# Router in fp32 with tokens stationary, experts ranked by pair comparisons, and a re-ordered mixer and first heads

### What is the reference?

```python
def pool_branch(u, pool_w, pool_scale):      # windows 2, 4, 8, 16, one group of 128 columns each
    ...
        mean = (c - prev) / jnp.minimum(pos, float(win))[None, :, None]
        outs.append(mean - uf[..., sl])
    y = jnp.einsum('bsgc,gcd->bsgd', jnp.stack(outs, axis=2), pool_w)
    return y.reshape(bsz, seq, POOL_WIDTH) * pool_scale

def hybrid_mixer(x, w_in, ...):
    proj = x @ w_in
    ...
    return (g_ssm * y_ssm + g_pool * y_pool) @ w_out

def cross_attention(x, mem, wq, wk, wv, wo):
    ...
    scores = jnp.einsum('bshd,bmhd->bhsm', q, k) * (XHEAD_DIM ** -0.5)
    probs = jax.nn.softmax(scores.astype(jnp.float32), axis=-1)
    out = jnp.einsum('bhsm,bmhd->bshd', probs, v).reshape(bsz, seq, D_MODEL)
    return out @ wo

def moe_ffn(x, router, w1, w3, w2):
    xt = x.reshape(-1, d)
    logits = (xt @ router).astype(jnp.float32)
    top_val, top_idx = lax.top_k(logits, TOP_K)
    top_w = jax.nn.softmax(top_val, axis=-1)
    gates = jnp.sum(jax.nn.one_hot(top_idx, N_EXPERTS) * top_w[..., None], axis=1)
    out = jnp.zeros_like(xt)
    for e in range(N_EXPERTS):
        out = out + gates[:, e:e + 1] * swiglu_ffn(xt, w1[e], w3[e], w2[e])
    return out

# each sub-layer: x = layer_norm(ALPHA * x + y, g, b)
```

### Which lines change?

In layer 0 the second half of the attention values is computed before the pooling product, the state-space steps get other slots, the turned C matrices are made inside them, and the window means move from GpSimd to VectorE in one pass over all groups, as does the low part of the memory tokens. The scores and the softmax of heads 0 and 1 move between the units of the second query half. In the last layer norm before the experts VectorE takes two splits later. The router works on fp32 values, with the turned tokens stationary and the router's columns moving; each expert's logit is compared with every other one and the number that beat it is its place, with ties going to the lower number. The first selection is made straight from the ranks. The destination rows, the list of extra jobs, the gates' weights and the token numbers are worked out between the units of the first job, and this job starts when two of the four gathered pieces are copied out.

```diff
-        pair_only(("pool_mix", l))
+        if l:
+            pair_only(("pool_mix", l))
         halves("v", l, "xa_wv", D, (1,))
+        if l == 0:
+            pair_only(("pool_mix", l))
...
-        V_AT = [[6, 15, 17, 20], [0, 5, 10, 15]]
-        ROTATE_AT = [[14, 16, 19, 21], [1, 6, 11, 16]]
-        SCAN_AT = [[(15, 15), (17, 17), (20, 20), (22, 22)], [(2, 3), (7, 8), (12, 13), (17, 18)]]
-        BACK_AT = [[15, 17, 20, 22], [4, 9, 14, 19]]
-        JOIN_AT = [[16, 18, 21, 23], [5, 10, 15, 20]]
-        Y_AT = [[17, 19, 22, 23], [6, 11, 16, 21]]
+        V_AT = [[6, 10, 14, 18], [0, 5, 10, 15]]
+        ROTATE_AT = [[7, 12, 16, 20], [1, 6, 11, 16]]
+        SCAN_AT = [[(8, 8), (13, 13), (17, 17), (21, 21)], [(2, 3), (7, 8), (12, 13), (17, 18)]]
+        BACK_AT = [[9, 14, 18, 22], [4, 9, 14, 19]]
+        JOIN_AT = [[10, 15, 19, 22], [5, 10, 15, 20]]
+        Y_AT = [[12, 16, 20, 23], [6, 11, 16, 21]]
...
+                begin = gemms[("q", l, 1)]["first"]
+                splits_to(begin + 1)
                 exponent(0)
+                splits_to(begin + 2)
                 exponent(1)
+                queries(1)
...
-            act.wait_ge(ln_done, 2 * 5)
-            nc.scalar.activation(xts[:, 0, :, :], x_tok[:, :, :], ACT.Copy).then_inc(xts_hi, 1)
+            for t in range(TT):
+                act.wait_ge(ln_done, 2 * 4 + t + 1)
+                nc.scalar.activation(xts[:, 0, t, :], x_tok[:, t, :], ACT.Copy).then_inc(xts_hi, 1)
+                act.wait_ge(xt_done, 2 * 4 + t + 1)
+                count = KD if t == 0 else KD // 2
+                src = ps[:, 4 + 2 * t:6 + 2 * t, :].rearrange("p b (k t) -> p (b k) t", t=P)[:, 0:count, :]
+                nc.scalar.activation(x_turned[:, 0:count, t * P:(t + 1) * P], src, ACT.Copy).then_inc(xt_hi, 1)
             nc.scalar.activation(acc[:, :, :], x_tok[:, :, :], ACT.Copy, scale=ALPHA).then_inc(w1_free, 1)
-            act.wait_ge(scored, 1)
-            nc.scalar.activation(logits_t, ps[0:EXPERTS, 4, 0:T], ACT.Copy).then_inc(scored_out, 1)
-            warm(ACT.Exp)
-            act.wait_ge(expo_in, 1)
-            nc.scalar.activation(rs[:, 3, :], rs[:, 2, :], ACT.Exp).then_inc(expo_done, 1)
...
+            for r, i in enumerate(GATHER_ORDER):
+                tokens_out(i, r, 0)
...
+            dve.wait_ge(ms_hi, 1)
+            for h in range(2):
+                tt(ms[:, 8 + 4 * h:12 + 4 * h, :], wave[:, 2048 + 1024 * h:3072 + 1024 * h].rearrange("p (k t) -> p k t", t=T),
+                   ms[:, 4 * h:4 * h + 4, :].bitcast(F32), ALU.subtract).then_inc(ms_ready, 1)
+                next_split()
...
+            def all_window_means():
+
+                add(nc.vector.memset(sum_a[:, :, 0:PAD], 0.0))
+                add(nc.vector.memset(sum_b[:, 1:KS, 0:PAD], 0.0))
+                link(tt(sum_a[:, :, PAD:], u_pool[:, :, PAD:], u_pool[:, :, PAD - 1:PAD + T - 1], ALU.add))
+                link(tt(sum_b[:, 1:KS, PAD:], sum_a[:, 1:KS, PAD:], sum_a[:, 1:KS, PAD - 2:PAD + T - 2], ALU.add))
+                link(tt(sum_a[:, 2:KS, PAD:], sum_b[:, 2:KS, PAD:], sum_b[:, 2:KS, PAD - 4:PAD + T - 4], ALU.add))
+                link(tt(sum_b[:, 3, PAD:], sum_a[:, 3, PAD:], sum_a[:, 3, PAD - 8:PAD + T - 8], ALU.add))
+                for g in range(KS):
+                    s = (sum_a, sum_b)[g % 2]
+                    add(tt(s[:, g, PAD:2 * PAD], s[:, g, PAD:2 * PAD], inv_count[:, g, :], ALU.mult))
+                settle()
+                for g in range(KS):
+                    s, u = (sum_a, sum_b)[g % 2], u_pool[:, g, :]
+                    add(tt(u[:, PAD:2 * PAD], s[:, g, PAD:2 * PAD], u[:, PAD:2 * PAD], ALU.subtract))
+                    stt(u[:, 2 * PAD:], s[:, g, 2 * PAD:], 0.5 ** (g + 1), u[:, 2 * PAD:], ALU.mult, ALU.subtract).then_inc(pooled, 1)
+                settle()
+                dve.wait_ge(pooled, KS)
...
+                if l == 0 and i == BACK_AT[0][0]:
+                    dve.wait_ge(k0_done, 1)
+                    settle()
+                    turned_c(nc.vector, order, 0, [prod[:, 512 * k:512 * k + 512] for k in range(4)], c1_ready, lambda: None)
+                    dve.wait_ge(c1_ready, 1)
+                if l == 0 and i == WINDOWS_AT:
+                    evacuated(dve, ("in", 0, 1))
+                    dve.wait_ge(h_ready, 1)
+                    settle()
+                    all_window_means()
...
+                begin = gemms[("q", l, 1)]["first"]
+                splits_to(begin + 1)
                 maximum(0)
+                splits_to(begin + 2)
                 divide(0)
                 maximum(1)
+                splits_to(gemms[("q", l, 1)]["end"])
...
-                rest = layer_norm(3 * l + 1, [paired_source(("o", l, c), c) for c in range(2)], x_tok,
+                rest = layer_norm(3 * l + 1, [paired_source(("o", l, c), 2 * l * c) for c in range(2)], x_tok,
...
+            def lo_of_tokens(t):
+                dve.wait_ge(xts_hi, t + 1)
+                tt(xts[:, 1, t, :], x_tok[:, t, :], xts[:, 0, t, :].bitcast(F32), ALU.subtract).then_inc(xts_ready, 1)
+
+            cnt, over_, incl, pos, base_o, sel_o, one8, base_c = [ovf[:, i, :] for i in range(8)]
             dve.wait_ge(ln_done, 2 * 5)
-
-            dve.wait_ge(xts_hi, 1)
-            tt(xts[:, 1, :, :], x_tok[:, :, :], xts[:, 0, :, :].bitcast(F32), ALU.subtract).then_inc(xts_ready, 1)
-
-            nc.vector.memset(gsel_t[:, :, :], 0.0).then_inc(w3_free, 1)
-            nc.vector.memset(y_sb[:, :], 0.0).then_inc(y_ready, 1)
-            cnt, over_, incl, pos, base_o, sel_o, one8, base_c, low = [ovf[:, i, :] for i in range(9)]
+            lo_of_tokens(0)
+            add(tt(lower, iota8[:, :].unsqueeze(1).broadcast_to([P, EXPERTS, EXPERTS]),
+                   iota8[:, :].unsqueeze(2).broadcast_to([P, EXPERTS, EXPERTS]), ALU.is_lt))
+            dve.wait_ge(xt_done, 2 * 5)
+            nc.vector.tensor_copy(x_turned[:, KD // 2:KD, P:2 * P], ps[:, 7, :].rearrange("p (k t) -> p k t", t=P)).then_inc(xt_ready, 1)
+            lo_of_tokens(1)
+            splits_to(N0)
+            nc.vector.memset(gsel_t[:, 0, 0:1], 0.0).then_inc(w3_free, 1)
+            nc.vector.memset(y_sb[:, 0:1], 0.0).then_inc(y_ready, 1)
             add(nc.vector.memset(one8, 1.0))
-            add(ts(low, iota8[:, :], -8.0, None, ALU.add))
             add(ts(base_c, iota8[:, :], -128.0, 128.0 * (EXPERTS - 1), ALU.mult, ALU.add))
             dve.wait_ge(logits_done, 1)
-            link(nc.vector.tensor_copy(lg, ps[:, 5, 0:TT * EXPERTS].rearrange("p (t e) -> p t e", t=TT)))
-
-            def best(scores, m, i_, oh):
-
-                link(nc.vector.tensor_reduce(m, scores, AX_X, ALU.max))
-                link(tt(eq, scores, per_token(m), ALU.is_equal))
-                link(tt(eq, eq, per_expert(low), ALU.mult))
-                link(nc.vector.tensor_reduce(i_, eq, AX_X, ALU.min))
-                link(tt(oh, per_expert(low), per_token(i_), ALU.is_equal))
-
-            best(lg, m1, i1, oh1)
-            link(stt(lg2, oh1, -1e30, lg, ALU.mult, ALU.add))
-            best(lg2, m2, i2, oh2)
-            tt(both, oh1, oh2, ALU.add).then_inc(picked, 1)
+            link(nc.vector.tensor_copy(lg, ps[:, 0:2, 0:EXPERTS]))
+            others, own = [lg.unsqueeze(k).broadcast_to([P, TT, EXPERTS, EXPERTS]) for k in (2, 3)]
+            add(tt(beaten[:, :, :, 0, :], others, own, ALU.is_gt))
+            link(tt(beaten[:, :, :, 1, :], others, own, ALU.is_equal))
+            link(tt(beaten[:, :, :, 1, :], beaten[:, :, :, 1, :], lower.unsqueeze(1).broadcast_to([P, TT, EXPERTS, EXPERTS]), ALU.mult))
+            link(nc.vector.tensor_reduce(count, beaten.rearrange("p t e s f -> p t e (s f)"), AX_X, ALU.add))
+            ts(both, count, 2.0, None, ALU.is_lt).then_inc(picked, 1)
+            add(ts(oh1, count, 0.0, None, ALU.is_equal))
+            add(ts(oh2, count, 1.0, None, ALU.is_equal))
+            dve.wait_ge(picked, 1)
+            dve.wait_ge(ranked, 1)
+            link(nc.vector.tensor_copy(rank_all[:, :, :], ps[:, 6, 0:(TT + 1) * EXPERTS].rearrange("p (t e) -> p t e", t=TT + 1)))
+            dve.wait_ge(moe_in, 32)
+            for t in range(TT):
+                ts(sel[:, t, :], iota[:, :], rank_all[:, t, 0:1], both[:, t, 0:1], ALU.is_equal, ALU.mult).then_inc(sel_ready, 1)
+            add(tt(tmp, oh1, lg, ALU.mult))
+            link(tt(eq, oh2, lg, ALU.mult))
+            add(nc.vector.tensor_reduce(m1, tmp, AX_X, ALU.add))
+            link(nc.vector.tensor_reduce(m2, eq, AX_X, ALU.add))
             tt(diff, m2, m1, ALU.subtract).then_inc(expo_in, 1)
 
-            dve.wait_ge(ranked, 1)
...
+            def place():
+
+                rank = rank_all[:, 0:TT, :]
+                add(ts(over_, rank_all[:, TT, :], 128.0, None, ALU.is_gt))
+                add(stt(dexp, per_expert(iota8[:, :]), 128.0, rank, ALU.mult, ALU.add))
+                link(ts(hi_r, rank, 128.0, None, ALU.is_ge))
```

(148 more changed lines are left out.)

43 lines of the change are left out of this document (5 added, 38 removed).

### What does the profiler show before the change?

How to read it: one execution, slowest core, us unless ns; L and a number is a source line. 1 busy time by engine, 2 the same in 40 slices (tenths; PEclk the granted TensorE clock), 3 DMA queues, 4 the chain that set the end, 5 groups by cost and what they waited for, 6 DMA issues and landing times.

```text
span 1801.9 us, 24645 instructions
## 1 busy us (share of the span) xinstructions
PE 1726.9 (96%) x9656; PEld 1477.4 (82%) x9656; DVE 1480.6 (82%) x1662; ACT 1094.3 (61%) x1154; POOL 186.2 (10%) x224
## 2 busy tenths in 40 slices
PE   7897999999999999869999999999999999999996
PEld 7787897999999989748888888888888888888785
DVE  7988765696568777468989889989999899899898
ACT  5432443433443344428787777787777777877774
POOL 3400000793004000010000000000000000000100
PEclk9998999999999999969999999999999999999999
DMA  8442553656553456329999999999999999999995
GB/s 307 135 164 75 171 188 94 239 178 194 183 171 118 129 176 220 97 94 338 368 374 360 376 379 364 358 382 374 365 365 377 375 359 371 379 374 357 394 373 218
DMA packets 171355, 491.72 MB, mean 273 GB/s; under 512 B 15088, under 2 KB 17152, under 8 KB 171104
## 3 DMA queue, kind: packets, MB, share of 16 engines
q1 hardware_dynamic: 165200, 468.25, 71.9%
q0 software_dynamic: 5616, 19.73, 2.9%
q10 hardware_dynamic: 416, 2.10, 0.3%
HBM read 484.25 MB, written 5.77 MB: 272 GB/s over the span
## 4 chain that ended last, share of the span: by engine, by line
PE 86%; DVE 9%; ACT 2%; issue 1%; DMA 1%; SPq 0%; DVEq 0%; ACTq 0%
PE ps L1890 34%; PE ps L1895 17%; PE ps L1522 6%; PE ps L1527 6%; PE ps L1523 6%; PE ps L1540 3%; PE ps L1541 3%; PE ps L1545 3%; DVE w_lo L827 2%; PE ps L1880 1%; PE ps L1615 1%; PE ps L1749 1%; PE ps L1633 1%; DVE tiny L1019 1%; PE ps L1727 1%
## 5 line engine op out<-in xcount | busy, mean ns | idle before, releaser
L827 DVE TENSOR_TENSOR w_lo<-raw,w_hi 128x1024 fp32r<-128x1024 f32 x889 | 1091.2, 1256 | 231.4 <-ACT w_hi L573 138.5
L769 ACT ACTIVATE w_hi<-raw 128x1024 fp32r<-128x1024 f32 x672 | 701.1, 1061 | 150.5 <-PE ps L1895 139.1
L1890 PE MATMUL ps<-w_hi,xe 128*128 128x512 f32 x1792 | 495.6, 398 | 1.2 <-issue 0.7
L573 ACT ACTIVATE w_hi<-raw 128x1024 fp32r<-128x1024 f32 x217 | 229.1, 1059 | 301.8 <-PE ps L1527 199.1
L1890 PEld LDWEIGHTS ps<-w_hi,xe 128*128 128x128 f32 x1792 | 335.0, 189 | 79.7 <-ACT w_hi L769 0.9
L1895 PE MATMUL ps<-w_lo,xe 128*128 128x512 f32 x896 | 282.4, 396 | 0.1
L1522 PE MATMUL ps<-xs,w_hi 128*128 128x256 f32 x1024 | 257.0, 288 | 12.8 <-ACT w_hi L573 8.6
L1523 PE MATMUL ps<-xs,w_hi 128*128 128x256 f32 x1024 | 254.5, 286 | 0.0
L1890 PE MATMUL ps<-w_hi,het 128*128 128x512 f32 x896 | 248.8, 399 | 0.0
L1522 PEld LDWEIGHTS ps<-xs,w_hi 128*128 128x128 f32 x1024 | 199.3, 195 | 15.8 <-DVE xs L844 6.9
L1895 PEld LDWEIGHTS ps<-w_lo,xe 128*128 128x128 f32 x896 | 168.5, 188 | 41.5 <-DVE w_lo L827 1.0
(11 more groups left out here) (373 smaller groups left out, 1679.1 us busy)
## 6 DMA issues: line engine op xcount, KB each, us to landing
raw<-in_moe_w SPq DMA_DIRECT2D x675, 512.0 KB, 5.5
raw<-in_ffn_w SPq DMA_DIRECT2D x66, 512.0 KB, 4.2
raw<-in_w_in SPq DMA_DIRECT2D x48, 512.0 KB, 4.0
raw<-in_xa_wv SPq DMA_DIRECT2D x16, 512.0 KB, 3.7
raw<-in_xa_wk SPq DMA_DIRECT2D x16, 512.0 KB, 3.7
raw<-in_w_out SPq DMA_DIRECT2D x16, 512.0 KB, 3.7
raw<-in_xa_wq SPq DMA_DIRECT2D x16, 512.0 KB, 4.1
raw<-in_xa_wo SPq DMA_DIRECT2D x16, 512.0 KB, 5.0
```

The source lines that it names most:

```text
L573: nc.scalar.activation(w_hi[:, n % SPLIT, :], raw[:, n % RAW, :], ACT.Copy).then_inc(hi_ready, 1)
L769: nc.scalar.activation(w_hi[:, m % SPLIT, :], raw[:, m % RAW, :], ACT.Copy).then_inc(hi_ready, 1)
L827: tt(w_lo[:, n % SPLIT, :], raw[:, n % RAW, :], w_hi[:, n % SPLIT, :].bitcast(F32), ALU.subtract).then_inc(lo_ready, 1)
L1890: mm(ps[:, banks + h_, :], x(k0 + i), wh[:, i, 512 * h_:512 * h_ + 512], start=(first_ and i == 0 and x is x_hi), stop=False, skip_group_c ...
```

### How long did it take before?

| | before |
|---|---|
| time, median of 3 runs | 1805.4 us (1804.43 to 1807.02) |
| profiled execution's own time | 1803.66 us |
| its span in the profile | 1801.9 us |
| TensorE busy | 1726.9 us (96%) |
| VectorE busy | 1480.6 us (82%) |
| ScalarE busy | 1094.3 us (61%) |
| GpSimd busy | 186.2 us (10%) |
| granted TensorE clock, mean | 0.979 |

### What happened to the run time?

Run time went down by 1.4%.

The changed kernel takes 1781.19 us (median of 4 runs, 1780.66 to 1781.84), the kernel before on the same chip 1806.21 us (4 runs, 1804.43 to 1809.74). The ratio is 0.9863, with a 95% interval of 0.9851 to 0.9875: faster by 25.0 us or 1.4%. The profiled executions took 1803.66 and 1781.84 us, their spans are 1801.9 and 1780.0 us.

What follows compares the result with a forecast made beforehand. TensorE was taken to bound the kernel from about 815 us, so gains lie in its earlier waits. Layer-0 mixer 4.5, heads 3 and router net about 5 sum to 12.5 us, so 1793 us, range 1784 to 1801.

Steps and rivals of the forecast that it cites:

- moved work is a burden of 7 us on VectorE in layer 0: Mixer of layer 0: window means and memory-token split, about 7 us, come to VectorE from GpSimd; 4.5 us saved overall.
- the new slots: Mixer of layer 0: state work over more slots fills VectorE's idle time; TensorE waits 9.2 us for joined states; 4.5 us saved.
- the first heads: Attention: scores and softmax of heads 0 and 1 move under the second half of the queries; 1.5 us a layer, 3 us.
- the fp32 router: Router logits: a copy and two transposes fewer, but 32 fp32 instructions take about 9 us, starting earlier; no gain.
- fewer linked steps: Router: waits for choice and selection shrink about 1.1 and 2.5 us; one product less 0.5, earlier job 0.7, layer norm about 1.
- the steps put off: First expert job: some 7 us of small operations land where VectorE has little slack; may cost 1 us.
- a microsecond saved ahead of the expert jobs reaches the end: From about 815 us TensorE never rests, so time saved earlier, where it waits, should reach the end; no separate size.

### Why was the prediction right in direction and wrong in size?

By the traces 21.9 us were gained where 12.5 were forecast. The largest part of the gain, 8.9 us, and the largest error, for 4.5 were forecast, lie in the mixer of layer 0, and the main cause there is GpSimd's work beside VectorE from 37 to 65 us in the kernel before: put back into the changed kernel, it costs 8.6 us. The other parts are 7.5 us in the last layer norm and the router, 5.7 us in the first heads of the two layers and 1.6 us by the clock in layer 1, less 1.8 us lost in the expert jobs. In the mixer of layer 0 the change moved GpSimd's two pieces of work, the low part of the memory tokens and the window means, to VectorE. The timeline of the kernel before (start us, us, instruction, count), GpSimd and then VectorE:

```profile
36.98 4.67 POOL L1434 TENSOR_TENSOR ms<-wave,ms 128x2048 fp32r<-128x2048 f32 x1 [29.97 <-ACT ms L644]
41.60 1.31 POOL L1438 TENSOR_TENSOR router_s<-router,router_s 128x64 fp32r<-128x64 f32 x1
```

```profile
37.55 5.19 DVE L827 TENSOR_TENSOR w_lo<-raw,w_hi 128x1024 fp32r<-128x1024 f32 x1
```

and of the kernel after, VectorE's split of the same unit:

```profile
37.42 1.23 DVE L843 TENSOR_TENSOR w_lo<-raw,w_hi 128x1024 fp32r<-128x1024 f32 x1
```

The split began 0.57 us behind GpSimd's subtraction and ended at 42.74 us, 1.1 us after GpSimd's end at 41.65: it stood still for nearly the whole of the other's instruction and then ran at its own speed. By the Trainium skill, page "SBUF — State Buffer", section "Who interferes with whom", a VectorE instruction with two inputs in SBUF contends with a GpSimd instruction that reads SBUF, because its second input comes through the read interface that the two share, and the shared port pair is an exclusive lock. This trace agrees, with 5.19 us against 1.23. The splits between 37 and 68 us, before and after (busy us, mean ns of one, idle before):

```profile
L827 DVE TENSOR_TENSOR w_lo<-raw,w_hi 128x1024 fp32r<-128x1024 f32 x7 | 13.9, 1981 | 0.2
```

```profile
L843 DVE TENSOR_TENSOR w_lo<-raw,w_hi 128x1024 fp32r<-128x1024 f32 x10 | 12.2, 1223 | 0.2
```

Step by step:

- **That moved work is a burden of 7 us on VectorE in layer 0, leaving 4.5 us of gain.** This step failed. The moved work does cost VectorE time, and about what was said (the two subtractions of the memory tokens 2.4 us, the window means 5.6), but it had cost more where it was: with it and a few small operations on GpSimd, VectorE's splits between 37 and 68 us took 1981 ns in the mean instead of 1223, and the fourth 512 columns of the input projection ended at 67.3 us instead of 56.9. With the two moves alone in the kernel before, they end at 56.6 us and the kernel takes 6.2 us less. With the two pieces put back into the changed kernel it takes 8.6 us more, and with 28 useless additions on GpSimd, which nothing waits for, 14.5 us more, of which up to 7 can be a lower clock.
- **That the new slots are what brings the gain in layer 0, by shortening TensorE's wait for the joined states.** This step failed too. That wait is 8.8 us after and was 9.2 before. What vanished is TensorE's wait for the low parts of the weights, 8.6 us, 7.4 of them between 45 and 90 us; over the whole mixer its waits fell from 29.9 to 21.7 us, at a granted clock of 0.95 in both. The slots appear to help keep the gain: by the end of the mixer, slots and order without the moves are 1.1 us ahead of before (2.4 if the slow start of that run is taken off), the moves without the slots 3.3, both together 8.9. The moves alone are 10.7 us ahead at 57 us; 2.5 us go in a new wait of TensorE for the window means, 1.4 in waits for low parts, and about 3.4 by the clock. So some of the difference between 3.3 and 8.9 us is the clock and the place of the window means in that run, and how much is the slots' alone is not shown.
- **That the first heads give 1.5 us in each layer.** Right that the overlap takes waits away, too small, and only in part the waits that were named. The two traces show 3.6 us in layer 0 and 2.1 in layer 1. The waits of the weighted sums for the turned probabilities, from which the term was read, went from 7.4 to 6.1 us in the two layers; the other 2.5 us are waits for the probabilities themselves, which are gone. Together they are 1.9 us a layer. In layer 0 about 1.7 us more are the clock: 3.4 us at the lower level in the kernel before, in which eight products of the weighted sums took 3.52 us where they otherwise take 1.99, and none after. With the overlap undone alone, the kernel took 1791.2 us, 10.0 more than the changed one; by the traces 3.8 and 4.8 us of that lie in the two layers, 1.9 us of waits in each, and most of the rest goes with the clock (3.4 us at the lower level in layer 0, a mean of 0.57 over 8 us in layer 1).
- **That the fp32 router gives nothing up to the logits.** Wrong by 1.8 us. From the end of the layer norm to the first VectorE operation on the logits it was 10.4 us (779.7 to 790.1) and is 8.6 us (762.4 to 771.05). The 32 fp32 instructions take 6.83 us, and not 9, at the same granted clock of 0.50: the 0.57 us of two such instructions was their time from start to end, and does not scale with their number. The 30 beyond the first two add 0.21 us each. These are the rows before, 24 products and then the two transposes, and after:

```profile
784.05 5.29 PE L1801 MATMUL ps<-xs,router_s 128*8 128x256 f32 x24 [2.37 <-DVE xs L1074]
789.80 0.29 PE L1806 MATMUL ps<-ident,he 8*128 8x8 f32 x2 [0.46 <-ACT he L746]
```

```profile
764.18 6.83 PE L1867 MATMUL ps<-router,k_sb 128*128 128x8 f32 x32
```

- **That fewer linked steps give 1.1 us for the choice, 2.5 for the selection, and 0.5, 0.7 and 1 for ranks, job start and layer norm.** Right: 1.0, 2.3, 0.4, 0.9 and 1.1 us by the traces. With the destination rows put ahead of the selection again, its wait went from 1.1 to 3.7 us and the kernel from 1781.2 to 1783.9 us.
- **That the steps put off cost 1 us in the first job.** Right: 1.0 us between its units 9 and 19. With three of the four steps run beside the gathering the loss was gone. By that trace they are free there, though the kernel's time, 1781.4 us, does not show it.
- **That a microsecond saved ahead of the expert jobs reaches the end.** Nearly: of 23.7 us at their first product 21.9 are left at the end of the span. Beside the 1.0 us above, 0.4 went in the first two units and 0.75 late in the jobs; the reason for these was not looked for.
- **What no term covered.** 1.6 us came from layer 1's mixer, where the change does next to nothing. It goes with the granted clock: from 524 to 575 us before it was 0.93, over the same units after it was 0.97.

### What carries over to other kernels?

Before pricing work that moves from GpSimd to VectorE by its own duration, look at what VectorE did while GpSimd had it: the same line and shape with a mean far above its usual one (1981 ns against 1223) is time that comes back with the move. Read the wait list down to the rows that are not where the change seems to act: the wait for the weight splits early in the kernel (8.6 us) was as long as the one for the joined states (9.2 us), and it is the one that vanished. And take the pace of back-to-back TensorE instructions from a long run of them: two from start to end took 0.57 us, 32 took 6.83 us, and not 16 times 0.57.

### What did the runs show of the hardware that was not expected?

- VectorE stands still behind a running GpSimd subtraction (4.67 us): 5.19 us for an operation of 1.23 us. Even GpSimd additions of 256 elements, each 0.7 to 1.6 us, linked one behind the other, slow VectorE's operations of 512 elements from 685 to 1220 ns.
- GpSimd is slowed too. In the changed kernel with the useless additions, one of 256 elements took 0.74 us beside small VectorE operations and 1.60 us beside a split:

```profile
39.04 0.74 POOL L1504 TENSOR_TENSOR sum_second<-ln_gb,sum_second 128x256 f32<-128x256 f32 x1
...
42.44 1.60 POOL L1504 TENSOR_TENSOR sum_second<-ln_gb,sum_second 128x256 f32<-128x256 f32 x1
```

- The clock of TensorE drops to its lower level of 1.2 GHz for some microseconds (3.4 in the heads of layer 0 before) in places that are not the same from kernel to kernel. Kernels of identical work up to that point differed by 1.4 us at 22 us already (clock from 12 to 24 us 1.00 in the changed kernel, 0.86 with GpSimd's work put back). Comparisons under about 2 us need the trace from a point behind such a stretch, and not the total.
